# GLA prompt branch: scores times values once per 128-token block and head, ahead of the chunk loop

**Profile.** One profiled execution on the slowest core, in us unless ns is written; L12 is line 12 of the kernel. 1 busy time (PEld: TensorE's weight loads), 2 busy tenths in 40 slices (PEclk: granted clock), 3 DMA queues, 4 the chain that ended last, 5 costly groups with the idle time before them and its releaser, 6 DMA issues.

```text
span 3185.0 us, 61445 instructions
## 1 busy us (share of the span) xinstructions
PE 3079.8 (97%) x24976; PEld 2965.2 (93%) x24976; DVE 1664.7 (52%) x2144; ACT 1181.7 (37%) x1590; POOL 109.9 (3%) x176
## 2 busy tenths in 40 slices
PE   8999999999999999999999999988999999999998
PEld 7999999999999988888888998878989999999998
DVE  5455445554544765555665556357454554455543
ACT  4333333333333632222263224335353333333333
POOL 1000000000100000000100001011000000000001
PEclk9999999999999999999999989889999999999999
DMA  5655555555454533234552346358546555555553
GB/s 165 169 158 162 176 164 160 159 170 172 128 172 140 176 98 96 87 105 122 157 178 85 98 119 190 97 171 277 176 134 170 159 160 177 164 160 159 170 171 112
DMA packets 599915, 482.51 MB, mean 151 GB/s; under 512 B 29010, under 2 KB 545597, under 8 KB 599389
## 3 DMA queue, kind: packets, MB, share of 16 engines
q1 hardware_dynamic: 575760, 428.45, 45.3%
q0 software_dynamic: 8592, 33.16, 3.3%
q10 hardware_dynamic: 15392, 18.43, 1.7%
HBM read 451.82 MB, written 28.10 MB: 151 GB/s over the span
## 4 chain that ended last, share of the span: by engine, by line
PE 85%; DVE 7%; ACT 3%; issue 2%; DMA 2%; ACTq 0%; DVEq 0%; SPq 0%; POOLq 0%
PE ps L392 25%; PE ps L393 24%; PE ps L394 24%; PE ps L1115 2%; DVE lo L753 2%; ACT hi L559 1%; PE ps L1396 1%; DMA rawsD<-kept 1%; PE ps L1110 1%; PE ps L1940 0%; PE ps L551 0%; DVE cvA L2043 0%; DMA raw<-in_w_branch 0%; PE ps L2312 0%; PE ps L1409 0%
## 5 line engine op out<-in xcount | busy, mean ns | idle before, releaser
L392 PE MATMUL ps<-xh,hi 128*128 128x288 f32 x4800 | 1456.3, 303 | 32.8 <-DVE lo L753 9.5
L393 PE MATMUL ps<-xl,hi 128*128 128x288 f32 x4800 | 1430.8, 298 | 0.0
L394 PE MATMUL ps<-xh,lo 128*128 128x288 f32 x4800 | 1429.3, 298 | 0.0
L753 DVE TENSOR_TENSOR lo<-raw,hi 128x1024 fp32r<-128x1024 f32 (+1 forms) x820 | 974.9, 1213 | 553.9 <-ACT hi L559 547.4
L559 ACT ACTIVATE hi<-raw 128x1024 fp32r<-128x1024 f32 (+1 forms) x820 | 832.0, 1042 | 839.5 <-PE ps L394 785.9
L392 PEld LDWEIGHTS ps<-xh,hi 128*128 128x128 f32 x4800 | 915.6, 191 | 66.0 <-issue 26.8
L393 PEld LDWEIGHTS ps<-xl,hi 128*128 128x128 f32 x4800 | 916.3, 191 | 0.5
L394 PEld LDWEIGHTS ps<-xh,lo 128*128 128x128 f32 x4800 | 916.3, 191 | 0.0
L393 PE MATMUL ps<-hidl,hi 128*128 128x288 f32 x1376 | 407.0, 296 | 0.0
L392 PE MATMUL ps<-hidh,hi 128*128 128x288 f32 x1376 | 406.9, 296 | 0.0
L394 PE MATMUL ps<-hidh,lo 128*128 128x288 f32 x1376 | 404.4, 294 | 0.0
(11 more groups left out here) (680 smaller groups left out, 2021.2 us busy)
## 6 DMA issues: line engine op xcount, KB each, us to landing
raw<-in_w_ff_up SPq DMA_DIRECT2D x688, 256.0 KB, 4.1
raw<-in_w_in SPq DMA_DIRECT2D x448, 256.0 KB, 3.0
raw<-in_w_ff_down SPq DMA_DIRECT2D x344, 256.0 KB, 3.3
raw<-in_w_out SPq DMA_DIRECT2D x64, 256.0 KB, 3.1
raw<-in_w_branch SPq DMA_DIRECT2D x48, 256.0 KB, 2.9
gatesD<-kept ACTq DMA_DIRECT2D x24, 288.0 KB, 3.5
gates<-gatesD POOLq DMA_DIRECT2D x8, 864.0 KB, 7.8
raw<-in_w_branch SPq DMA_DIRECT2D x48, 128.0 KB, 3.4
```

The lines of the kernel that those rows point to most:

```text
L392: pe.matmul(out, w, rh, start=start, stop=False)
L393: pe.matmul(out, w, rl, start=False, stop=False)
L394: return pe.matmul(out, wl, rh, start=False, stop=stop)
L753: dve.tensor_tensor(lo[:, q, 0:wide], raw[:, q, 0:wide], hi[:, q, 0:wide].bitcast(F32), SUB).then_inc(lo_ready[q], 1)
```

**Starting point.**

| what | value |
|---|---|
| median of 3 runs (lowest, highest) | 3188.9 us (3187.88, 3193.66) |
| span of the profiled execution | 3185.0 us |
| TensorE matmul busy | 3079.8 us (97%) |
| VectorE busy | 1664.7 us (52%) |
| ScalarE busy | 1181.7 us (37%) |
| chain that ended last, share of TensorE | 85% |

**Computes.**

```python
def _gla_chunked(q, k, v, gk, s0):
    ...
    bc = jnp.cumsum(gk, axis=-2)
    q_in = q * jnp.exp(bc)
    k_in = k * jnp.exp(-bc)
    causal = jnp.tril(jnp.ones((c, c), dtype=bool))
    attn = jnp.where(causal, jnp.einsum('bhnik,bhnjk->bhnij', q_in, k_in), 0.0)
    o_intra = attn @ v
    k_dec = k * jnp.exp(bc[..., -1:, :] - bc)
    a_last = jnp.exp(bc[..., -1, :])

    def step(s, xs):
        qi, kd, vv, al = xs
        o = jnp.einsum('bhck,bhkv->bhcv', qi, s)
        s = al[..., None] * s + jnp.einsum('bhck,bhcv->bhkv', kd, vv)
        return s, o
    ...
    return _from_chunks(o_intra + jnp.moveaxis(o_inter, 0, 2), t), s
```

**Change tried.** The six products of scores and values of each chunk are replaced by six products per block, 128 x 128 x 128 each, ahead of the chunk loop. They open the accumulation in PSUM over the block's 128 token columns, and the state products of each chunk accumulate onto their 32 columns. The key-value products now end a chunk. ScalarE copies the block's output once, in two activations of 384 elements in each partition in place of eight of 96, after `weave` of three chunks' units, and TensorE waits for that copy once, after the last chunk.

```diff
--- before.py
+++ after.py
@@ -2296,25 +2296,26 @@
                 e.need("mats")
                 e.need("B_tok_kept")
                 if n == P:
+
+                    for p in range(3):
+                        for par in range(2):
+                            pe.matmul(ps[:, par, p * P:(p + 1) * P], t["vT"][:, 2 * p + par, :], t["qk"][:, 3 * par + p, :],
+                                      start=p == 0, stop=False, skip_group_check=True)
                     for j in range(nch):
                         u = slice(CP * j, CP * j + CP)
                         for p in range(3):
                             for par in range(2):
                                 h = slice(64 * par, 64 * par + 64)
-                                pe.matmul(ps[:, par, p * CP:(p + 1) * CP], t["s"][h, p, :], t["rr"][h, p, u],
-                                          start=p == 0, stop=False, skip_group_check=True)
+                                pe.matmul(ps[:, par, p * P + CP * j:p * P + CP * j + CP], t["s"][h, p, :], t["rr"][h, p, u],
+                                          start=False, stop=j == nch - 1 and p == 2, skip_group_check=True)
                         for p in range(3):
                             for par in range(2):
                                 h = slice(64 * par, 64 * par + 64)
-                                pe.matmul(ps[h, 3, p * P:(p + 1) * P], t["klT"][u, p, h], t["vT"][u, 2 * p + par, :], start=True, stop=True)
-                        for p in range(3):
-                            for par in range(2):
-                                mm = pe.matmul(ps[:, par, p * CP:(p + 1) * CP], t["vT"][u, 2 * p + par, :], t["qk"][u, 3 * par + p, u],
-                                               start=False, stop=p == 2, skip_group_check=True)
+                                mm = pe.matmul(ps[h, 3, p * P:(p + 1) * P], t["klT"][u, p, h], t["vT"][u, 2 * p + par, :], start=True, stop=True)
                         e.mark(mm, "sc_os")
                         weave(U["bsco"])
                         e.need("sc_s_kept")
-                        e.need("sc_o_kept")
+                    e.need("sc_o_kept")
                 else:
                     for p in range(3):
                         pe.wait_ge(sem(f"B_s0_{p % 2}"), 16 * (p // 2 + 1))
@@ -2367,13 +2368,13 @@
                 e.mark(act.activation(t["vT"][0:n, :, :], region(2, n, P), ACT.Copy), "B_tok_kept")
                 weave(U["bprod"])
                 if n == P:
-                    for j in range(nch):
-                        e.need("sc_os")
-                        for par in range(2):
-                            ins = act.activation(ybuf[:, YB + par:YB + 6:2, t0 + CP * j:t0 + CP * j + CP],
-                                                 ps[:, par, 0:3 * CP].rearrange("p (h t) -> p h t", t=CP), ACT.Copy)
-                        e.mark(ins, "sc_o_kept")
-                        weave(U["bsco"])
+                    weave(U["bsco"] * (nch - 1))
+                    e.need("sc_os", nch)
+                    for par in range(2):
+                        ins = act.activation(ybuf[:, YB + par:YB + 6:2, t0:t0 + P],
+                                             ps[:, par, 0:3 * P].rearrange("p (h t) -> p h t", t=P), ACT.Copy)
+                    e.mark(ins, "sc_o_kept")
+                    weave(U["bsco"])
                 else:
                     e.mark(act.activation(proj[:, 12:18, 0:NT], proj[:, 12:18, 0:NT], ACT.Silu), "fin_rs")
                     for p in range(3):
```

**Effect.** Faster: a run takes 0.52% less time than it did.

The changed kernel takes 3170.04 us (median of 7 runs, 3161.05 to 3173.71) beside 3188.9 us for the kernel before (7 runs, 3177.42 to 3193.66). The ratio is 0.9948, 95% interval 0.9934 to 0.9962. On 3188.9 us this is 16.6 us less, interval 12.1 to 21.0 us; the two medians lie 18.9 us apart.

The account below looks back on a forecast made before the run. The prediction took TensorE to bound the kernel where the change acts: 11.6 us removed less 3.2 us added is 8.4 us, so 3188.9 becomes about 3180.5 us, range 3175 to 3185.

Parts of the forecast that it names:

- TensorE bounds the chunk loops: Chunk loops of both prompt blocks: TensorE busy throughout (9.60 of 9.60, 6.80 of 6.80 us), so its removed time shortens the span.
- Removed 11.6 us, added 3.2 us by the rows of the transposes: Eight chunks lose 1.45 us each; two blocks gain 12 passes each, 2.6 to 5.1 us for both, taken as 3.2.
- VectorE still has time to update the state: Chunk end: VectorE stands ready (33.8 us waiting, eight times) and has all the woven matmuls to update the state; no cost.
- ScalarE's single copy counted as nothing: Block end: output written once in two wider copies; next block's score products wait behind six woven units; counted as nothing.
- The step that failed: Chunk loops: denser small products might slow the clock in five more chunks, 1.6 us each, giving 3188.5 us; same: 0.28.
- the store waits keep their amount: Woven projection work in the prompt blocks: it and its store waits were claimed to stay the same, with no time counted.

**Why the prediction was wrong.**

The main cause of the outcome: the six narrow products of scores and values in each 32-token chunk cost TensorE time twice, once by their own 1.45 us a chunk, and once because its clock fell to the lower of its two levels, 1.2 GHz in place of 2.4, during chunks that held them. Taking them out gave 8.9 us net of the first (11.6 us less the 2.7 us of the wide products that replace them) and, in the profiles, 4.6 us of the second inside the chunk loops. The clock's part is shown most directly by two kernels that add six products to each chunk of the changed one, in the same place: with narrow ones the first block's loop took 27.11 us at a granted clock of 0.87, with full ones 23.75 us at 1.00, and the kernels were 10.8 us apart, of which the products' own time is 0.9 us.

The other kernels agree. The three that keep 32-column score products once per chunk in their old place (the kernel before, the one with only the single copy, the one whose products read 128 rows), and the one that adds such products to the changed kernel all have the clock at 0.87 to 0.93 in the first block's loop, and the four without them (the changed kernel twice, the one with the copy per chunk, the one with full products added) all have 1.00. The fall doesn't come in every chunk: the kernel before had it in three of eight, and with narrow products added to the changed kernel the second block's loop stayed at 1.00. What decides in which chunk it comes isn't shown. Each of these clocks is from one profile of its kernel.

Point by point:

- That TensorE bounds the chunk loops, so that its removed time comes off the span: right. It was busy for the whole of each loop, before and after.
- Removed 11.6 us, added 3.2 us by the rows of the transposes: right. The wide products took 1.34 us a block, 2.7 us in all, the lower end of the estimate, and the net is 8.9 us.
- That VectorE still has time to update the state: right, though what ends a chunk now is the keys-times-values product and not, as was written, the state product. It waited for TensorE in all eight chunks, 21.2 us in all, and TensorE never waited for it in the loops.
- ScalarE's single copy counted as nothing: with the copy alone the kernel stayed at 1.0006 of before. With the products alone it reached 0.9965, with both 0.9947; the intervals leave open whether the copy helps beside the products.
- The step that failed: the clock was taken as a risk of the new form, "if denser small products brought such a stretch to the five chunks that now have none", and nowhere as a gain. The trace of the kernel before gave reason to ask for one. Three of the eight chunks already had a stretch at the lower level, at about 1.5 us each, while TensorE was busy for every microsecond; each began 0 to 1.2 us after the chunk's small products, and the change takes 1.45 of their 3.04 us out of each chunk. The sum put this term at nothing, and it measured 4.6 us in the loops. Of the changed kernel's 16.6 us, 13.5 us are then accounted for, 0.9 us more lie between the last chunk and the sample block, and the other 2.2 us are within the interval of 12.1 to 21.0 us.
- That the store waits keep their amount: off by about 1 us, to the good. Ahead of the sample block the chain now holds two stores in a row (5.74 and 4.51 us) in place of one (5.54 us), but TensorE was idle there for 0.7 us in place of 1.9. A second profile of the changed kernel has one store of 6.05 us on its chain and 1.0 us of idle time. The stretch became 2.4 us shorter, 0.9 us more than its removed products.

The clock's term as seen in the loops explains most of the miss but not all of it. With 8.9 and 4.6 us the sum gives 3175.4 us, still just inside the range; the ratio gives 3172.3 us and the median was 3170.04. The mean granted clock, 0.9778 beside 0.9755, is worth about 7 us by the estimate 0.0023 x 3180, so some of the clock's gain may lie outside the loops, but no profile shows where. Part of the rest is chance: the kernel before had medians of 3184.65 and 3186.79 us in 28 and 17 later runs, below the 3188.9 us used here.

In the Trainium skill, the page "TensorE: Matmul & The Clock Gate" (Part 1, "What's actually happening") says that the throttled state of TensorE's clock is the default and that activity releases it. The kernels here agree as to the direction: with full products (1.34 us a chunk) it stayed at 1.00, where with narrow ones of nearly the same cost (1.45 us) it fell to 0.87 in the same loop. The same page's section "LDWEIGHTS (loading the stationary operand)" says that the time of a weight load goes by its columns and that a load of 32 rows costs as much as one of 128. The trace agrees: with 32 rows and with all 128 the loads had medians of 187 and 192 ns and the 12 passes took 1.45 and 1.46 us. The wide products, with four times the moving columns, took 1.34 us.

**What to carry to other kernels.**

Six products on the same rows with 128 weight columns cost 1.45 us with 32 moving columns and 1.34 us with 128, so work that is masked anyway is better done once at full width than in narrow pieces per chunk. Where TensorE is busy all through a stretch and PEclk is below 1, ask which instructions stand ahead of the fall before costing them by duration alone: here taking some of them out gave back 4.6 us in the loops beyond their time. When a store comes up on the chain, see how long TensorE itself is idle there: two stores of 10.3 us together went with 0.7 us of idle time.

**What the runs showed of the hardware.**

- TensorE's granted clock fell with no idle time of TensorE in the profile: 0.87 over 27.12 us in which it was busy for 27.12 us. The woven matmuls then went from 0.13 to 0.24 us each, within 1.2 us after 3.04 us of small products.
- Two sets of 12 passes in the same place, 1.45 us on the chain with 32 moving columns and 1.53 us with 128, gave loops of 27.11 us and 23.75 us in the first block. Where the clock stayed at 1.00 with both, in the second block, the loops took 20.42 and 20.09 us.
- The lower clock came with 32 rows and with 128 alike: with 32-column products of 128 rows the loops' clock was 0.93 and 0.92, with three stretches at the lower level in eight chunks, as with 32 rows.
- Twelve passes took 0.79 us for products of 64 rows whose two row halves alternate, and 1.45 us for products that all use the same 32 rows; both have 128 weight columns and 32 moving ones.
